# Order of a decoder layer's s and u products, and of its first attention steps

### Which function is being tuned?

```python
def _diff_attention(q, k, v, lam, lam_init, subln_g, cos, sin):   # 4 heads, 2 score maps of width 64 each
    q, k = partial rope on 16 of 64 columns
    q = q * d ** -0.5
    s = where(kpos <= qpos, q k^T, -inf)
    p = softmax(s)                                    # for both maps
    o = (p[:, :, 0] - lam * p[:, :, 1]) @ v           # head width 128
    return rmsnorm(o, subln_g) * (1.0 - lam_init)

def _spatial_gating(z, ln_g, ln_b, w_s, b_s):
    u, v = z[..., :512], z[..., 512:]
    v = layernorm(v, ln_g, ln_b)                      # then in chunks of 128 tokens, 4 groups of 128 columns
    sv = einsum('gts,bnsgc->bntgc', tril(w_s), v) + b_s
    return u * sv

mod = silu(c) @ ada_w + ada_b
shift1, scale1, gate1, shift2, scale2, gate2 = split(mod, 6)
h = x * (1.0 + scale1) + shift1
proj = h @ w_in                                       # columns q, k, v, u, s: 512 each
attn_out = _diff_attention(q, k, v, ...)
sgu_out = _spatial_gating(gelu(proj[..., 1536:]), ...)
mix = concat([attn_out, sgu_out]) @ w_o
x = layernorm(ALPHA * x + gate1 * mix, ln1_g, ln1_b)
h2 = x * (1.0 + scale2) + shift2
ffn = (silu(h2 @ w_gate) * (h2 @ w_up)) @ w_down      # D_FF = 2816
x = layernorm(ALPHA * x + gate2 * ffn, ln2_g, ln2_b)
```

### What was edited?

In every stage the four s products now stand in front of the four u products, with `sgB` behind the next s product; `finB` and `ot` of the stage before stand behind the first s product, and `h` of the next stage behind them. The first attention steps (three scores and two values, in wide stages one score) stand among the u products. In stage 0 they stand among the s products, which there stay behind u. The broadcasts of the modulation rows of the second sequence and of the feed-forward part are issued earlier in the filler, the parameters and the first transfers of stage 1 are loaded earlier, and hT of stage 1 waits for single s products. The tile gT is cut in two, so that the first three parts of w_down lie elsewhere, and seven parts are issued before the last stores, where six of them were issued behind the last w_o product and one behind h2T. Left out of the diff: the moved declaration of `sgs2`, and `gT_of(f)` in place of `gT[:, f, :]` in TensorE's and VectorE's programs.

```diff
--- before.py
+++ after.py
@@ -187,13 +188,19 @@
     for k in range(3, 6):
         upw(k)
     gate(7)
-    gT = sB("gT", [128, NF, 512], BF16)
+    NLOW = 10
+    gT_low = sB("gT_low", [128, NLOW, 512], BF16)
     upw(7)
-    wd = [sB("wd%d_sb" % k, [128, 2, D], BF16) for k in range(NF // 2)]
+    wd = [sB("wd%d_sb" % k, [128, 2, D], BF16) for k in range(3)]
+    gT_high = sB("gT_high", [128, NF - NLOW, 512], BF16)
+    wd += [sB("wd%d_sb" % k, [128, 2, D], BF16) for k in range(3, NF // 2)]
     ln2g = sB("ln2g", [128, D], F32)
     ln2b = sB("ln2b", [128, D], F32)
     xr2 = [sB("xr%d" % i, [128, D], F32) for i in range(2)]
     esB.close()
+
+    def gT_of(f):
+        return gT_low[:, f, :] if f < NLOW else gT_high[:, f - NLOW, :]
 
     def stage_of(gi, half, kc):
         if gi in early_stage:
@@ -231,6 +238,10 @@
             out += [(("sv", gb, tt), 0.45)]
             if nx and tt < 2:
                 out += [(("h", gb + 1, tt + 2), 0.0), (("hT", gb + 1, tt + 2), 0.0)]
+            if tt == 1 and gb == BATCH2 - 2:
+                out += [(("bc", "S", 1, 1), 0.0), (("bc", "T", 0, 1), 0.0)]
+            elif tt == 1 and gb == LAST - 1:
+                out += [(("bc", "S", 4, 0), 0.0), (("bc", "T", 3, 0), 0.0)]
             if (gb, tt) == (0, 1):
                 out += [(("mod", 2, 0), 0.9), (("mod", 2, 1), 0.9)]
             if gb == LAST and tt in (1, 2):
@@ -264,11 +275,17 @@
                 out += [(("qkT", gb + 1, tt - 1, w), 0.0) for w in range(2 if kv else 1)]
         if nx:
             out += [(("qkT", gb + 1, 3, w), 0.0) for w in range(2 if kv else 1)]
-        if gb == BATCH2 - 2:
-            out += [(("bc", "S", 1, 1), 0.0), (("bc", "T", 0, 1), 0.0)]
-        elif gb == LAST - 1:
-            out += [(("bc", "S", 4, 0), 0.0), (("bc", "T", 3, 0), 0.0)]
+        if gb == LAST - 1:
+            out += [(("xt",), 0.0)]
         return out
+
+    def early_steps(gb, n):
+
+        if gb in WIDE:
+            return [("score", gb, 0, 0)] if n == 6 else []
+        return {4: [("score", gb, 0, 0)],
+                5: [("score", gb, 0, 1), ("value", gb, 0, 0)],
+                6: [("score", gb, 0, 2), ("value", gb, 0, 1)]}.get(n, [])
 
     def between_blocks(gb):
 
@@ -281,16 +298,18 @@
                 if tt > 0:
                     out += [("qkT", gb, tt - 1, 1)]
             out += [("qkT", gb, 3, 1)]
-        if gb + 1 < NGB:
-            out += [("h", gb + 1, 0)]
+        for tt in range(4):
+            out += [("s", gb, tt, 0), ("s", gb, tt, 1)]
+            if tt > 0:
+                out += [("sgB", gb, tt - 1)]
+            if tt == 0:
+                out += [("finB", gb - 1, 3), ("ot", gb - 1, 3)]
+                if gb + 1 < NGB:
+                    out += [("h", gb + 1, 0)]
+        out += [("sgB", gb, 3)]
         for j in range(4):
             out += [("u", gb, j, 0), ("u", gb, j, 1)]
-            out += [("s", gb, j, 0), ("s", gb, j, 1)]
-            if j > 0:
-                out += [("sgB", gb, j - 1)]
-            if j == 0:
-                out += [("finB", gb - 1, 3), ("ot", gb - 1, 3)]
-        out += [("sgB", gb, 3)]
+            out += early_steps(gb, 4 + j)
         if gb + 1 < NGB:
             out += [("h", gb + 1, 1)]
         else:
@@ -303,13 +322,16 @@
         work = filler(gb)
         total = sum(cost for _, cost in work)
         weight = [0.17 + 0.85 * (512 - q0_of(gb, kt)) / 512 for kt in range(nkt)]
-        whole = 4 * sum(weight)
+        done = 0 if gb in WIDE else 2
+        whole = 4 * sum(weight) - sum(weight[:done])
         steps = [(h, kt) for h in range(4) for kt in range(nkt)]
         ahead = 2 if gb in WIDE else 1
-        out, spent, passed = [("score", gb) + st for st in steps[:ahead]], 0.0, 0.0
+        out, spent, passed = [("score", gb, 0, 1)] if gb in WIDE else [], 0.0, 0.0
         work = list(work)
         for h in range(4):
             for kt in range(nkt):
+                if (h, kt) < (0, done):
+                    continue
                 n = h * nkt + kt + ahead
                 out += [("score", gb) + st for st in steps[n:n + 1]]
                 out += [("value", gb, h, kt)]
@@ -335,10 +357,12 @@
     plan += [("v", 0, 0, 0), ("v", 0, 0, 1)]
     plan += [("qkT", 0, 3, w) for w in range(2)]
     plan += [("v", 0, tt, p) for tt in range(1, 4) for p in range(2)]
+    plan += [("h", 1, 0)]
     plan += [("u", 0, j, p) for j in range(4) for p in range(2)]
-    plan += [("h", 1, 0), ("h", 1, 1)]
+    plan += [("h", 1, 1)]
     for tt in range(4):
         plan += [("s", 0, tt, 0), ("s", 0, tt, 1)]
+        plan += early_steps(0, 4 + tt)
         if tt > 0:
             plan += [("sgB", 0, tt - 1)]
     plan += [("sgB", 0, 3)]
@@ -392,7 +416,7 @@
     pair1_users = {}
     for it in plan:
         kind = it[0]
-        if kind == "score" and it[1] in WIDE and not inside_wide:
+        if kind == "score" and it[1] in WIDE and it[2:] == (0, 1):
             inside_wide = True
             pair1_users[it[1]] = [last_on.get(2), last_on.get(3)]
         elif kind == "finA" and it[1] in WIDE and it[2] == 3:
@@ -424,7 +448,7 @@
                 "sv": "catsgu", "wo": "ywo", "mod": "modev"}[g[0]], g
 
     def hT_last(gb):
-        return "s", gb, 3
+        return ("u", gb, 3) if gb else ("s", gb, 3)
 
     p_no = {}
     for it in plan:
@@ -787,7 +811,7 @@
             n = p_no[(gb, h, kt)]
             if n >= 3:
                 act.wait_ge(sem("pv"), at("pv", p_order[n - 3]))
-            if n == 0:
+            if n == 3:
                 a = act.activation(out=lams[:, 2:4], in_=lams[:, 0:2], func=AF.Exp)
                 a._wait_ge(sem("lam"), at("lam", "sum"))
                 up(a, "lamexp")
@@ -1055,7 +1079,7 @@
 
         for it in plan:
             kind, args = it[0], it[1:]
-            if it == ("u", 0, 0, 0):
+            if it == ("q", 0, 0, 0):
                 params()
             elif it == ("finA", 0, 0):
                 lam_last()
@@ -1260,7 +1284,7 @@
             n = h * nkt_of(gb) + kt
             if gb == LAST and n in (2, 10, 18):
                 if n == 2:
-                    pool.wait_ge(sem("proj"), at("proj", ("s", LAST, 3)))
+                    pool.wait_ge(sem("proj"), at("proj", ("u", LAST, 3)))
                 load_g(n // 8)
                 load_u(n // 8)
             elif gb == LAST and n in (22, 34, 50):
@@ -1296,16 +1320,20 @@
 
         pool.wait_ge(sem("pv"), at("pv", (LAST, 3, nkt_of(LAST) - 1)))
         load_g(7)
+        pool.wait_ge(sem("ofin"), at("ofin", (LAST, 3)))
+        load_u(7)
+        load_d(0)
+        load_d(1)
         lnA(LAST - 1, 3)
+        pool.wait_ge(sem("catatt"), at("catatt", (LAST, 3)))
+        load_d(2)
         for tt in range(4):
             lnA(LAST, tt)
         pool.wait_ge(sem("wo_mm"), at("wo_mm", ("wo", LAST, 3, 1)))
-        load_u(7)
-        for k in range(6):
+        for k in range(3, 7):
             load_d(k)
         for tt in (1, 3):
             pool.wait_ge(sem("h2T%d" % tt), at("h2T%d" % tt, 0))
-        load_d(6)
         for tt in range(4):
             pool.wait_ge(sem("yout%d" % tt), at("yout%d" % tt, LAST))
         for k in range(7, NF // 2):
@@ -1332,7 +1360,6 @@
         up(sp.dma_start(out=adabT[:], in_=adabT_d[:, :]), "adabT", None, 16)
 
         def params():
-            sp.wait_ge(sem("win0"), 16)
             up(sp.dma_start(out=sglg[:], in_=sglg_d[0:1, :].partition_broadcast(128)), "param", None, 16)
             up(sp.dma_start(out=sglb[:], in_=sglb_d[0:1, :].partition_broadcast(128)), "param", None, 16)
             sp.wait_ge(sem("sgzero"), at("sgzero"))
@@ -1368,6 +1395,7 @@
             load_a1(0, tt)
         up(sp.dma_start(out=cos_t[:], in_=cos_d[:, :]), "rot", None, 16)
         up(sp.dma_start(out=sin_t[:], in_=sin_d[:, :]), "rot", None, 16)
+        params()
 
         def late_params():
             up(sp.dma_start(out=ln1g[:], in_=ln1g_d[0:1, :].partition_broadcast(128)), "ln1p", None, 16)
@@ -1397,14 +1425,16 @@
             up(sp.dma_start(out=dst[:], in_=src), "bc" + which, (gi, b), 16)
 
         def hT_t(gb, tt):
-            if tt == 0:
+            if gb == 1:
+                sp.wait_ge(sem("proj"), at("proj", ("s", 0, tt)))
+            elif tt == 0:
                 sp.wait_ge(sem("proj"), at("proj", hT_last(gb - 1)))
             sp.wait_ge(sem("hmod"), at("hmod", (gb, tt)))
             up(sp.dma_start_transpose(out=hT[:, :, tt * 128:(tt + 1) * 128], in_=(hb0, hb1)[tt % 2][:]), "hT%d" % tt, gb, 16)
 
         def h2T_t(blk, tt):
             if tt == 0 and blk == 0:
-                sp.wait_ge(sem("proj"), at("proj", ("s", LAST, 3)))
+                sp.wait_ge(sem("proj"), at("proj", ("u", LAST, 3)))
             elif tt == 0:
                 sp.wait_ge(sem("up"), at("up", blk * NF - 1))
             sp.wait_ge(sem("h2mod"), at("h2mod", (blk, tt)))
@@ -1463,9 +1493,9 @@
                 row(*args)
             elif kind == "bc":
                 bc(*args)
-                if args == ("T", 3, 0):
```

(15 more changed lines are left out.)

### Where does the old version spend its time?

The page is one execution under the profiler, slowest core; times in us unless marked ns, Lnnn a source line. Parts: engine busy times, 40 slices in busy tenths (PEclk is TensorE's granted clock), DMA queues, the critical chain, the costliest instruction groups (busy, mean ns, idle before and its releaser), DMA issues.

```text
span 1783.1 us, 26966 instructions; the slowest of 8 cores (1771.3 to 1783.1 us)
## 1 busy us (share of the span) xinstructions
PE 1639.0 (92%) x9731; PEld 781.4 (44%) x9731; DVE 979.7 (55%) x1678; ACT 539.1 (30%) x796; POOL 349.8 (20%) x252
## 2 busy tenths in 40 slices
PE   1788999979888999899989999999999999999998
PEld 1434444445443444455434444444444444444443
DVE  0176887666688887657717236263272542724526
ACT  0345456657433556676110110101101011010110
POOL 1021120110101010153214123041140410413101
PEclk9889999989998999999998999999999999999999
DMA  9979773343346442499595114032140220402201
GB/s 172 149 127 193 134 163 91 82 102 78 78 98 124 101 111 69 103 189 164 135 196 148 52 36 130 1 95 94 28 150 0 78 89 18 143 6 66 77 0 71
DMA packets 172293, 175.70 MB, mean 99 GB/s; under 512 B 112419, under 2 KB 135299, under 8 KB 172166
## 3 DMA queue, kind: packets, MB, share of 16 engines
q1 hardware_dynamic: 139846, 136.76, 29.8%
q0 software_dynamic: 32320, 37.23, 14.8%
HBM read 151.36 MB, written 33.60 MB: 104 GB/s over the span
## 4 chain that ended last, share of the span: by engine, by line
PE 72%; DMA 9%; DVE 8%; issue 5%; ACT 2%; POOL 2%; SPq 1%; another core or an unknown queue 0%; DVEq 0%; ACTq 0%; POOLq 0%
PE bank L676 17%; PE pair L657 16%; PE pair L662 15%; PE bank L607 5%; PE pair L513 5%; PE pair L585 3%; PE bank L513 3%; DMA catA<-ob 2%; PE pair L557 2%; DMA V<-ada_w 2%; DMA wd_sb<-w_down 2%; PE bank L557 2%; ACT P L794 2%; PE pair L495 1%; PE pair L590 1%
## 5 line engine op out<-in xcount | busy, mean ns | idle before, releaser
L1111 DVE TENSOR_TENSOR gT<-pair,sg 128x512 bf16<-128x512 f32 x176 | 121.3, 691 | 420.0 <-PE pair L662 419.9
L833 ACT ACTIVATE sg<-pair 128x512 f32<-128x512 f32 x176 | 105.1, 597 | 794.3 <-PE pair L657 794.3
L794 ACT ACTIVATE P<-pair 128x1024 bf16<-128x1024 f32 (+1 forms) x320 | 280.8, 899 | 181.4 <-PE pair L585 101.3
L657 PE MATMUL pair<-h2T,wg_sb 128*128 128x512 bf16 x1408 | 332.6, 379 | 0.3 <-issue 0.3
L662 PE MATMUL pair<-h2T,wu_sb 128*128 128x512 bf16 x1408 | 332.6, 379 | 0.0
L676 PE MATMUL bank<-wd_sb,gT 128*128 128x512 bf16 x1408 | 310.1, 383 | 9.6 <-DMA wd_sb<-w_down 9.6
L676 PEld LDWEIGHTS bank<-wd_sb,gT 128*128 128x128 bf16 x1408 | 137.9, 98 | 180.4 <-issue 17.0
L657 PEld LDWEIGHTS pair<-h2T,wg_sb 128*128 128x128 bf16 x1408 | 137.6, 98 | 166.4 <-issue 0.4
L662 PEld LDWEIGHTS pair<-h2T,wu_sb 128*128 128x128 bf16 x1408 | 137.5, 98 | 166.4
L607 PE MATMUL bank<-V,P 128*128 128x129 bf16 x2176 | 182.6, 225 | 1.5 <-ACT P L794 1.1
L513 PE MATMUL pair<-w_in_sb,hT 128*128 128x512 bf16 x656 | 165.2, 391 | 13.4 <-DMA w_in_sb<-w_in 7.6
(11 more groups left out here) (148 smaller groups left out, 1556.3 us busy)
## 6 DMA issues: line engine op xcount, KB each, us to landing
xbuf<-x SPq DMA_DIRECT2D x64, 512.0 KB, 5.6
y<-xbuf SPq DMA_DIRECT2D x32, 512.0 KB, 3.9
xt<-y SPq DMA_DIRECT2D x32, 512.0 KB, 4.6
xr<-y SPq DMA_DIRECT2D x32, 512.0 KB, 3.7
y<-xr SPq DMA_DIRECT2D x32, 512.0 KB, 2.7
wd_sb<-w_down POOLq DMA_DIRECT2D x11, 512.0 KB, 32.9
w_in_sb<-w_in POOLq DMA_DIRECT2D x2, 2048.0 KB, 61.3
wg_sb<-w_gate POOLq DMA_DIRECT2D x3, 1024.0 KB, 14.7
```

Of the source, the lines that this page charges most:

```text
L657: mm = pe.matmul(banks[bg][:, :], wg[k][:, kc, fc * 128:(fc + 1) * 128], h2T[:, kc, :], start=(kc == 0), stop=(kc == 7))
L794: a = act.activation(out=Pt[n % 3][:, :, q0:512], in_=pairs[pair_of(gb, kt)][:, :, q0:512], func=AF.Exp, scale=0.125)
L833: a = act.activation(out=sg[f % 2][:], in_=banks[2 * (f % 2)][:, :], func=AF.Silu)
L1111: i = v.tensor_tensor(out=gT[:, f, :], in0=banks[2 * (f % 2) + 1][:, :], in1=sg[f % 2][:], op=ALU.mult)
```

### What were the times without the change?

| | |
|---|---|
| time, median of 3 runs | 1786.46 us (1777.18 to 1786.76) |
| profiled execution | 1784.12 us, span of its slowest core 1783.1 us |
| spans of the 8 cores | 1771.3 to 1783.1 us |
| PE busy | 1639.0 us (92%) |
| DVE, ACT, POOL busy | 979.7, 539.1, 349.8 us |
| PE idle in 0 to 1000 us | 135.7 us |
| PE idle in 1000 to 1784 us | 9.4 us |
| attention part, feed-forward part | up to about 833 us, from then on |

### What did the forecast say?

Up to the feed-forward part TensorE was taken to set the end, waiting for ScalarE at every stage's start. The terms 10 - 9 - 11 - 2 = -12 us gave 1775 us, range 1762 to 1792.

### Did it help?

The kernel needs nearly the same time, 0.21% more.

The changed kernel takes 1786.11 us (median of 20 executions) where the kernel before takes 1782.73 in the same comparison: a ratio of 1.0021 with a 95% interval of 1.0011 to 1.003, about 4 us slower.

The account below looks back on a forecast made before the run.

Parts of the forecast that it names:

- +10 for the early attention steps: Stage starts: four waits of about 1.6 us per plain stage for one of 2.8; eight stages lose about 10 us.
- -9 for the waits of w_o products for catA: Before the last ot: next batch's rows no longer stand there, finB precedes h; waits of 6.0 + 3.0 us mostly go.
- -11 for w_down: Feed-forward part: only four w_down parts follow the last stores; 9.6 us of waits and slow matmuls among them go.
- -2 for the start and stage 0: Start and stage 0: earlier parameters and per-tile hT gain about 2 us.
- the waits at the stage starts: Each stage's start: TensorE waits for ScalarE's Exp table load (1.28 us) and first Exp (1.02); second score waits 2.79 us.
- the strongest way to the other side: Plain stages: table rounds exposed at full 4.2 us, clock low, 5 us lost each, about 1797 us; slower by over 0.5%: 0.14.
- The rest of the sum, 22 us of gain: Outside the early steps: catA waits -9, w_down and slow matmuls -11, earlier parameters and per-tile hT -2 us.

### Why was the prediction right in the sum of its gains and wrong on the cost of the early steps?

It forecast 1775 us, 12 us of gain, from four terms: +10 for the early attention steps, -9 for the waits of w_o products for catA (the attention's output), -11 for w_down, -2 for the start and stage 0. The kernel came out 0.21% slower (ratio 1.0021, interval 1.0011 to 1.003), some 4 us.

The main cause is that the early attention steps cost 24.8 us (give or take 4) and not 10. They stand among products that ScalarE evicts with Gelu, while their own function is Exp, and ScalarE loads a table at each change between the two: 58 table loads of 1283 ns against 18 without the early steps and 18 before, 51 us more of ScalarE. With the early steps taken out and all else of the change kept, the kernel took 1765.85 us, ratio 0.9882. When the Gelu was replaced by a copy, with which 3 loads are left, the kernel with early steps (ratio 0.9815) and without them (0.9821) took the same time within some 6 us. So their cost is that of the table changes; their place in the order costs nothing in sum that can be told, as it loses some 4 to 6 us in stage 0 and gains some 7 in the later stages.

- That the waits at the stage starts are ScalarE's table load and first Exp, and that the change would turn two loads into eight in a plain stage: right, count and all. A round of load, Gelu, load and Exp was put at 4.2 us and measured 4.24. The Trainium skill, page "ScalarE: Activation LUTs", section "Table sets: the hidden batching unit", advises to batch ScalarE's calls by table set and not by function. By that advice the change had to lose where it interleaves the two, and the trace agrees, with 40 loads more and 24.8 us.
- The size of that term: wrong, and this is the step that failed. It took four waits of 1.6 us for one of 2.8 in each plain stage, less 2 us of slow matmuls, 1.6 us net, and stage 0 like the others (in stage 2 the waits for Exp measured 0.50, 1.57 and 2.43 us). For the seven later stages that makes some 8 us, and they cost 11.4 together (give or take 5): near. Stage 0 cost 13.4 us by itself (with the early steps left out in stage 0 only the kernel took 1773.37 us, ratio 0.9946), where the prediction had 1.6 of loss beside 2 of gain. There the Exps stand among the s products, on which the next stage's hT transposes wait. GpSimd waits for the last of those before it computes what head 0's normalisation needs, and the early steps bring VectorE to that normalisation sooner: on one core it stood idle 8.04 us, and a transpose of TensorE that needs VectorE's rope waited 7.2 us behind it. That wait stood with the copy too (7.1 us), so it comes of the order.
- A wait not foreseen at all: the first score of stages 2, 5 and 6, now some products earlier, comes before the last kT transpose has landed (up to 4.7 us, 11.1 in all on the slowest core of the changed kernel; none before). It stood with the copy too (7.9 us), where the later stages gained, so what it adds to the 11.4 us isn't shown.
- The sentence on the strongest way to the other side had this mechanism, table rounds exposed at full length, 5 us for each plain stage, with 1797 us. The direction was that, but no plain stage behind stage 0 lost 5 us (3.6 at most by the medians of the cores), and stage 0 lost more than twice that.
- The rest of the sum, 22 us of gain: right as a sum. Without the early steps the change gains 1.18%, 21 us. The feed-forward part is 13.1 us shorter (934.2 against 947.3), where 11 were forecast, and the five waits for w_down of 9.6 us are gone. The waits for catA, 9.0 us on the slowest core before, are gone as well, and without the early steps the stages 1 to 7 are 6.5 us shorter (649.5 against 656.0), where 9 were forecast. No run took one of these two parts back alone, so that each gain comes of its own part is read from the traces and not shown by a run.
- The 2 us for an earlier start and stage 0: not there. The six parameter transfers, issued at once, share the DMA engines with the weights that the start waits for, and the first product with w_in starts 8.2 us later. With the parameters put back the first product started 7.2 us sooner again and the kernel took the same time (1787.94 us, ratio 1.0009, interval 0.9993 to 1.0024): at 185 us the two traces stand at the same point. The earlier start is spent in stage 0, where ScalarE now waits for VectorE's work on the parameters and the second score waits 2.8 to 8.6 us instead of 0.8 to 1.3. With the early steps out as well, putting them back brought 2.5 us by the medians (1763.38 against 1765.85 us), which the intervals can't tell from nothing.

Open is how stage 0's 13.4 us divide exactly. In the traces stage 0 is 12.4 us longer with the early steps, and 4 to 6 us longer with the copy in place of Gelu, so that much is order and the rest tables. The later stages gained the order's part back as long as no table had to change. An order of stage 0 in which GpSimd doesn't stand at the hT transpose was not tried.

### What carries over to other kernels?

Before work is moved into an engine's wait, write down the order that each of the other engines gets from it, not that of the waiting engine alone. Here TensorE's gap of 2.8 us was filled with its own work, and ScalarE paid for it with six more table loads of 1.28 us in each plain stage. And count the first stage apart: it has loads and one-time waits that the others don't have, and made about half of the loss.

A gain at the very start of a kernel counts only once it is seen behind all that the same edit moves: with the parameters put back 7 us were there at 54 us and gone at 185 us, as the same edit put VectorE's work on the parameters in the way of the first Exps.

### What did the runs show of the hardware?

A table change between Gelu and Exp cost the load alone. In the changed kernel a Gelu ends at 293.66 us, the load starts at 293.67 and the Exp behind it at 294.96, so 1.30 us from end to start. The Trainium skill, page "ScalarE: Activation LUTs", section "What ACT_TABLE_LOAD costs", gives 1283 ns for the load, which the trace has to the nanosecond (1283), and a drain of 1380 ns on top, 2.66 us in all. No such drain stands between the instructions here. By the Trainium skill's 2.66 us, 40 changes would be some 106 us of ScalarE, an estimate; the profile has 51.

Parameter transfers issued ahead held up the weights at the start. In the stretch from 30 to 50 us of core 3 (length, then PE, PEld, DVE, ACT and POOL busy, granted clock, DMA share and GB/s), the changed kernel has

```profile
30.00:50.00 20.00, 0.00 (x0) 0.00 (x0) 0.00 (x0) 0.00 (x0) 0.00 (x0) 1.00 0.97 135
```

and the kernel before

```profile
30.00:50.00 20.00, 8.44 (x97) 8.17 (x97) 0.64 (x3) 6.07 (x8) 1.66 (x3) 1.00 1.07 166
```

The DMA engines are as good as full in both. Core 3 is the extreme: over the eight cores the changed kernel moves 135 to 175 GB/s in that stretch (median 159), the one before 163 to 167. So most of the delay isn't the lower rate but the volume: the six transfers are 966 KB (three of 256, one each of 128, 64 and 6), which at 165 GB/s take some 6 us, an estimate, of the 8.2 by which the first product is later. On core 3 the last part of ada_w was waited for 21.6 us instead of 11.7.
